# Gate and up of three feed-forward blocks as Strassen's seven block products

### What does this kernel compute?

```python
def _swiglu(x, w_gate, w_up, w_down):
    return (jax.nn.silu(x @ w_gate) * (x @ w_up)) @ w_down
...
    for i in range(DEPTH):
        h = _swiglu(x, ffn1_w_gate[i], ffn1_w_up[i], ffn1_w_down[i])
        x = _layer_norm(ALPHA * x + MACARON_WEIGHT * h, ln_gain[i, 0], ln_bias[i, 0])
...
        x = _layer_norm(ALPHA * x + m, ln_gain[i, 1], ln_bias[i, 1])
        h = _swiglu(x, ffn2_w_gate[i], ffn2_w_up[i], ffn2_w_down[i])
        x = _layer_norm(ALPHA * x + MACARON_WEIGHT * h, ln_gain[i, 2], ln_bias[i, 2])
```

### Which lines change?

FFN 0 stays as it was. In FFNs 1, 2 and 3 the first four chunks stay plain, and the other 18 (`COMBINED`) are each computed as the 2x2 block product of weights (2 row blocks of 512, 2 column blocks of 128) and activations (2 feature blocks of 512, 2 token halves of 256), in Strassen's form with seven block products (Winograd's variant, with shared sums). Each product is 4 k-tiles by 3 matmuls of 128x256, 84 in all. Four sums of activations (`T1` to `T4`) are made once per FFN; four sums of weights are made per chunk on VectorE, three in a new buffer `w_sum` that lies over `wl`, the fourth over a block of `w_raw`. ScalarE makes the seven high parts; the remainders of the three sums in `w_sum` are made on VectorE, the other four on GpSimd, which makes no high part for these chunks. The products are joined with five additions of 128x256 on VectorE, three of which TensorE then adds to in PSUM. The loops of these three FFNs are unrolled.

```diff
+PLAIN = 4
+BLOCK = KT // 2
+UNITS = 7
+COMBINED = FT - PLAIN
...
+        with ExitStack() as own:
+            self.w_sum = sb("w_sum", [P, 2, 8 * 256], ctx=own)
         self.wl = sb("wl", [P, 2, 8 * 256], F32R)
...
+    def pool_units(self, pool, c):
+        s, (st, n) = self.s, self.combined[c]
+        for u, src in ((0, self.raw_block(c, 0, 0)), (4, self.raw_block(c, 0, 1)), (5, self.raw_block(c, 1, 1)), (6, self.raw_block(c, 1, 0))):
+            pool.wait_ge(s["unit_hi"].sem, st.at("unit_hi", UNITS * n + u + 1))
+            s["w_lo"].up(pool.tensor_tensor(self.unit(self.wl, st, u), src, self.unit(self.wh, st, u).bitcast(F32), ALU.subtract))
...
+    def pe_multiply(self, st, u, region, xs, first):
+        hi, lo = self.unit(self.wh, st, u), self.unit(self.wl, st, u)
+        xh, xl = xs
+        for k in range(BLOCK):
+            for q, (a, b) in enumerate(((hi, xh), (hi, xl), (lo, xh))):
+                mm = self.nc.tensor.matmul(region, a[:, k], b[:, k], start=first and k == 0 and q == 0, stop=k == BLOCK - 1 and q == 2,
+                                           skip_group_check=not first)
+        return mm
+
+    def pe_products(self, pe, st, n):
+
+        s, c, bank = self.s, st.chunk0 + PLAIN + n, self.first_bank(n)
+        ra, rc, rd, rb = (self.ps[:, bank + b, 0:HALF] for b in range(4))
...
+        self.wait_chunk(pe, c, 0)
+        s["multiplied"].up(self.pe_multiply(st, 0, ra, self.x_block(0, 0), True))
+        pe.wait_ge(s["unit_lo"].sem, st.at("unit_lo", 3 * n + 1))
...
+        s["multiplied"].up(self.pe_multiply(st, 1, rb, self.t_parts("T2"), True))
+        pe.wait_ge(s["unit_lo"].sem, st.at("unit_lo", 3 * n + 2))
+        s["multiplied"].up(self.pe_multiply(st, 2, rd, self.t_parts("T3"), True))
+        pe.wait_ge(s["unit_lo"].sem, st.at("unit_lo", 3 * n + 3))
+        s["acc"].up(self.pe_multiply(st, 3, rc, self.t_parts("T1"), True))
+        self.wait_chunk(pe, c, 1)
+        pe.wait_ge(s["joined"].sem, st.at("joined", 5 * n + 1))
+        s["multiplied"].up(self.pe_multiply(st, 4, ra, self.x_block(1, 0), False))
+        self.wait_chunk(pe, c, 2)
+        pe.wait_ge(s["joined"].sem, st.at("joined", 5 * n + 2))
...
+        s["multiplied"].up(self.pe_multiply(st, 5, rd, self.t_parts("T4"), False))
+        self.wait_chunk(pe, c, 3)
+        pe.wait_ge(s["joined"].sem, st.at("joined", 5 * n + 3))
+        s["acc"].up(self.pe_multiply(st, 6, rc, self.x_block(1, 1), False))
...
+    def dve_blend(self, dve, st, n):
+
+        s, v, c = self.s, self.nc.vector, st.chunk0 + PLAIN + n
+        s1, s2, s3 = (self.unit(self.w_sum, st, u) for u in (3, 1, 2))
+        self.wait_units_free(dve, st, n, 0)
+        self.wait_landed(dve, c, 0)
+        self.wait_landed(dve, c, 1)
+        s["blended"].up(v.tensor_tensor(s1, self.raw_block(c, 1, 0), self.raw_block(c, 1, 1), ALU.add))
+        dve.wait_ge(s["blended"].sem, st.at("blended", 4 * n + 1))
+        s["blended"].up(v.tensor_tensor(s2, s1, self.raw_block(c, 0, 0), ALU.subtract))
+        s["blended"].up(v.tensor_tensor(s3, self.raw_block(c, 0, 0), self.raw_block(c, 1, 0), ALU.subtract))
+
+    def dve_blend_last(self, dve, st, n):
+        s, c = self.s, st.chunk0 + PLAIN + n
+        s2 = self.unit(self.w_sum, st, 1)
+        dve.wait_ge(s["blended"].sem, st.at("blended", 4 * n + 3))
+        s["blended"].up(self.nc.vector.tensor_tensor(self.raw_block(c, 1, 0), self.raw_block(c, 0, 1), s2, ALU.subtract))
+
+    def dve_unit_low(self, dve, st, n, u):
+        s = self.s
+        dve.wait_ge(s["unit_hi"].sem, st.at("unit_hi", UNITS * n + u + 1))
+        dve.wait_ge(s["blended"].sem, st.at("blended", 4 * n + 4))
+        s["unit_lo"].up(self.nc.vector.tensor_tensor(self.unit(self.wl, st, u), self.unit(self.w_sum, st, u), self.unit(self.wh, st, u).bitcast(F32), ALU.subtract))
...
+        if step == 0:
+            dve.wait_ge(s["multiplied"].sem, done(2))
+            dve.wait_ge(s["first_out"].sem, st.at("first_out", n + 1))
+            ins = v.tensor_tensor(u2, u2, rb, ALU.add)
+        elif step == 1:
+            dve.wait_ge(s["multiplied"].sem, done(3))
+            dve.wait_ge(s["joined"].sem, st.at("joined", 5 * n + 1))
+            ins = v.tensor_tensor(u3, u2, rd, ALU.add)
+        elif step == 2:
+            dve.wait_ge(s["acc"].sem, self.acc(c, 0))
+            dve.wait_ge(s["joined"].sem, st.at("joined", 5 * n + 2))
+            ins = v.tensor_tensor(rb, u3, rc, ALU.add)
+        elif step == 3:
+            dve.wait_ge(s["multiplied"].sem, done(5))
+            ins = v.tensor_tensor(rd, u2, rd, ALU.add)
+        else:
+            dve.wait_ge(s["acc"].sem, self.acc(c, 1))
+            ins = v.tensor_tensor(rc, u2, rc, ALU.add)
+        s["joined"].up(ins)
...
+        for n in range(COMBINED):
+            more = n + 1 < COMBINED
+            self.dve_join(dve, st, n, 0)
+            self.dve_join(dve, st, n, 1)
+            if pending is not None:
+                self.dve_hidden_low(dve, st, pending)
+                pending = None
+            if more:
+                self.dve_blend(dve, st, n + 1)
+            self.dve_join(dve, st, n, 2)
+            if more:
+                self.dve_blend_last(dve, st, n + 1)
+                self.dve_unit_low(dve, st, n + 1, 1)
+            self.dve_join(dve, st, n, 3)
+            if more:
+                self.dve_unit_low(dve, st, n + 1, 2)
+                self.dve_unit_low(dve, st, n + 1, 3)
+            self.dve_join(dve, st, n, 4)
+            if n % 2:
+                pending = (PLAIN + n) // 2
+                self.dve_hidden_product(dve, st, pending)
+        self.dve_hidden_low(dve, st, pending)
```

More of the change, by code:

```diff
@@ L156 @@
 LOG_EXP = "natural_log_exp_and_others"
+PLAIN = 4
+BLOCK = KT // 2
+UNITS = 7
+COMBINED = FT - PLAIN
+SEVEN = dict(t_full=4, t_hi=4, t_low=4, blended=4 * COMBINED, unit_hi=UNITS * COMBINED, unit_lo=3 * COMBINED,
+             multiplied=5 * COMBINED, joined=5 * COMBINED, first_out=COMBINED)
 FFN = dict(gate_act=FT, hid=FT, hid_hi=FT, hid_lo=FT, z_ready=KT + 2)
@@ L279, in plan @@
         self.stages, self.segments, chunk = [], [], 0
+        self.combined, self.after_combined = {}, set()
         base = dict(PRIMED)
@@ L284, in plan @@
             self.stages[-1].index_in_kind = sum(o.kind == kind for o in self.stages) - 1
+            if self.seven(kind, index):
+                for n in range(COMBINED):
+                    self.combined[chunk + PLAIN + n] = (self.stages[-1], n)
+                self.after_combined.add(chunk + FT)
             for count, loads in segs:
@@ L292, in plan, with seven @@
         self.chunks = chunk
+    @staticmethod
+    def seven(kind, index):
+        return kind == "ffn" and index > 0
     def describe(self, kind):
@@ L359, in split @@
         def split(c, turn, slot, parts, i):
+            if isinstance(c, int) and c in self.combined:
+                self.pool_units(pool, c)
+                return
             n = sum(part[2] * part[4] for part in parts)
@@ L363, in split @@
             pool.wait_ge(self.landed[slot][0], turn * 16 + 16)
-            pool.wait_ge(s["acc"].sem, 2 * c + 2)
+            pool.wait_ge(s["acc"].sem, 2 * c + (3 if isinstance(c, int) and c in self.after_combined else 2))
             parts = [slice(q * n // 4, (q + 1) * n // 4) for q in range(4)]
@@ L674, in wait_complete @@
         if st.per["x_ready"] >= KT:
-            dve.wait_ge(self.s["x_ready"].sem, st.at("x_ready", m + 1))
+            dve.wait_ge(self.s["x_ready"].sem, st.at("x_ready", KT if self.seven(st.kind, st.index) else m + 1))
     def dve_tail(self, dve, st, m, h, out_done, residue):
@@ L698, in act_complete @@
         u = self.ln_of(norm.kind, norm.index)[0]
-        for m in range(KT):
+        for m in (0, 4, 1, 5, 2, 6, 3, 7) if self.seven(st.kind, st.index) else range(KT):
             act.wait_ge(self.s["acts"].sem, st.at("acts", 0))
@@ L740, in tile @@
                 s["x_ready"].up(nc.scalar.activation(x, x, ACT.Identity, bias=bias))
-        self.act_complete(act, st)
+        if not self.seven(st.kind, st.index):
+            self.act_complete(act, st)
         for m in range(WHOLE):
@@ L1075, in stage_ffn @@
             norm.update(xh_ready=0, acts=0, x_ready=3 * KT)
+        if self.seven("ffn", n):
+            pairs = [self.halves(w, 0, KT, (256 * i, 0), 256) for i in range(FT // 2) for w in (g, u)]
+            down = []
+            for mp in range(4):
+                k0 = 0
+                for k in DOWN_PARTS:
+                    down.append(self.halves(d, k0, k, (256 * mp, 0), 256))
+                    k0 += k
+            return add(FFN, SEVEN, norm), [(1, pairs), (1, down)]
         return add(FFN, norm), [(FT // 2, pairs), (2, down)]
@@ L1082, in memory_ffn @@
         self.after_hidden = self.nc.sbuf_base
-        self.ada_raw = (self.sb("ada_raw", [P, 2, ADA_GROUP], F32, own), self.stats)
+        with ExitStack() as first:
```

(218 more changed lines are left out.)

15 lines of the change are left out of this document (13 added, 2 removed).

### Where does the old version spend its time?

The page is one execution under the profiler, slowest core; times in us unless marked ns, Lnnn a source line. Parts: engine busy times, 40 slices in busy tenths (PEclk is TensorE's granted clock), DMA queues, the critical chain, the costliest instruction groups (busy, mean ns, idle before and its releaser), DMA issues.

```text
span 3394.2 us, 48899 instructions
## 1 busy us (share of the span) xinstructions
PE 3336.1 (98%) x18812; PEld 2767.5 (82%) x18812; DVE 1502.4 (44%) x2307; ACT 804.0 (24%) x1416; POOL 2517.2 (74%) x2204
## 2 busy tenths in 40 slices
PE   9999999999999999999999999999999999999998
PEld 7888878888888888888887888887778788777887
DVE  6662562112311143444446113356756525776643
ACT  2110232110211122222233211131432323233322
POOL 9998787888788877666664888857666785756675
PEclk9999999999999999999999999999999999999999
DMA  6653223222223222212211233233222323222222
GB/s 222 195 191 114 74 87 95 91 96 94 92 91 98 91 98 88 75 63 75 75 63 63 87 99 98 92 94 92 69 75 60 90 82 100 90 69 69 66 84 75
DMA packets 325724, 315.70 MB, mean 93 GB/s; under 512 B 16785, under 2 KB 307121, under 8 KB 325297
## 3 DMA queue, kind: packets, MB, share of 16 engines
q1 hardware_dynamic: 304864, 276.86, 26.0%
q10 hardware_dynamic: 20688, 36.44, 3.3%
HBM read 306.44 MB, written 2.10 MB: 91 GB/s over the span
## 4 chain that ended last, share of the span: by engine, by line
PE 47%; issue 26%; POOL 21%; DVE 4%; ACT 1%; POOLq 0%; ACTq 0%; DMA 0%; DVEq 0%; SPq 0%
PE ps L1913 21%; POOL wh L371 14%; POOL wl L375 7%; PE ps L409 6%; PE ps L1560 4%; PE ps L620 3%; PE ps L1954 2%; PE ps L594 1%; PE ps L2493 1%; PE ps L1467 1%; PE ps L1437 1%; PE ps L2265 1%; PE ps L1450 1%; PE ps L914 1%; PE ps L2294 1%
## 5 line engine op out<-in xcount | busy, mean ns | idle before, releaser
L371 POOL TENSOR_TENSOR wh<-w_raw,zero 128x512 fp32r<-128x512 f32 (+2 forms) x1100 | 1157.1, 1062 | 848.1 <-PE ps L1913 341.1
L375 POOL TENSOR_TENSOR wl<-w_raw,wh 128x512 fp32r<-128x512 f32 (+2 forms) x1100 | 1417.0, 1298 | 0.0
L409 PE MATMUL ps<-xh,wh 128*128 128x512 f32 x1536 | 601.0, 391 | 5.4 <-POOL wl L375 4.1
L409 PE MATMUL ps<-xh,wl 128*128 128x512 f32 x1536 | 598.3, 390 | 0.0
L409 PE MATMUL ps<-xl,wh 128*128 128x512 f32 x1536 | 598.3, 390 | 0.0
L1913 PE MATMUL ps<-xh,wh 128*128 128x512 f32 x1056 | 436.0, 413 | 4.8 <-POOL wl L375 2.9
L1913 PE MATMUL ps<-xh,wl 128*128 128x512 f32 x1056 | 413.0, 391 | 0.0
L1913 PE MATMUL ps<-xl,wh 128*128 128x512 f32 x1056 | 412.9, 391 | 0.0
L409 PEld LDWEIGHTS ps<-xh,wh 128*128 128x128 f32 x1536 | 288.5, 188 | 69.6 <-POOL wl L375 7.2
L409 PEld LDWEIGHTS ps<-xl,wh 128*128 128x128 f32 x1536 | 288.5, 188 | 59.9 <-issue 1.0
L409 PEld LDWEIGHTS ps<-xh,wl 128*128 128x128 f32 x1536 | 288.5, 188 | 59.8
(11 more groups left out here) (375 smaller groups left out, 5895.4 us busy)
## 6 DMA issues: line engine op xcount, KB each, us to landing
w_raw<-in_w_in SPq DMA_DIRECT2D x120, 512.0 KB, 3.9
w_raw<-in_ffn_w_gate SPq DMA_DIRECT2D x88, 512.0 KB, 4.5
w_raw<-in_ffn_w_up SPq DMA_DIRECT2D x88, 512.0 KB, 4.7
w_raw<-in_attn_w_qkv SPq DMA_DIRECT2D x72, 512.0 KB, 4.3
w_raw<-in_ffn_w_down SPq DMA_DIRECT2D x64, 512.0 KB, 3.5
ada_raw<-in_ada_w ACTq DMA_DIRECT2D x24, 512.0 KB, 3.8
stats<-in_ada_w ACTq DMA_DIRECT2D x24, 512.0 KB, 3.7
w_raw<-in_ffn_w_down SPq DMA_DIRECT2D x32, 384.0 KB, 3.9
```

What stands on the lines that cost most here:

```text
L371: done.append(s["w_hi"].up(pool.tensor_tensor(hi[:, parts[q]], raw[:, parts[q]], zero, ALU.subtract)))
L375: s["w_lo"].up(pool.tensor_tensor(lo[:, parts[q]], raw[:, parts[q]], hi[:, parts[q]].bitcast(F32), ALU.subtract))
L409: mm = self.nc.tensor.matmul(out, a[:, slot, w], b(t), start=start and t == order[0] and q == 0, stop=stop and t == order[-1] and q == 2)
```

### How fast was the old version?

| | before |
|---|---|
| time, median of 3 | 3397.17 us (3395.87 to 3398.52) |
| span of the profiled execution | 3394.2 us |
| TensorE (PE) busy | 3336.1 us, 98% |
| weight loads (PEld) busy | 2767.5 us, 82% |
| GpSimd (POOL) busy | 2517.2 us, 74% |
| VectorE (DVE) busy | 1502.4 us, 44% |
| ScalarE (ACT) busy | 804.0 us, 24% |
| chain that ended last | PE 47%, issue 26%, POOL 21%, DVE 4%, ACT 1% |

### What was predicted before the run?

TensorE was taken to set the pace, at least 10.1 us per combined chunk, but in a cycle with a delayed VectorE: 0.6 us more per chunk, 32 us in all, giving 3428 us, between 3368 and 3475.

### What happened to the run time?

Run time went up by 1.4%.

| | before | after |
|---|---|---|
| time, median | 3396.76 us (4 runs, 3395.87 to 3398.52) | 3444.28 us (4 runs, 3441.09 to 3445.86) |
| ratio | | 1.0137, 95% interval 1.0124 to 1.0150 |
| span of the profiled execution | 3394.2 us | 3444.1 us |

The account below looks back on a forecast made before the run.

Parts of the forecast that it names:

- The ceiling: Combined gate and up chunks: TensorE needs at least 10.1 us instead of 10.9, so at most 0.8 us times 54 chunks, 43 us.
- The hold of VectorE by GpSimd: Combined chunks: VectorE's all-SBUF operations wait for GpSimd's remainders, one on weight sums, one on VectorE's remainders, about 2.3 us.
- The third join comes 1 us too late in most chunks: Combined chunks: the join the seventh product waits for, behind three weight sums, was put 1 us late around the VectorE-TensorE cycle.
- VectorE is behind by another 1.3 us where hidden tiles are finished: Combined chunks finishing hidden tiles: VectorE lags a further 1.3 us, giving 23 us for a pair against 21.8 before.
- The term of 0.6 us per chunk: Combined chunks: a pair takes 23 us against 21.8 before, so 0.6 us more per chunk, 32 us in all.
- The activation sums hide behind the four plain chunks: Start of each FFN: the activation sums were to be hidden by the four plain chunks, with no time added.

### Why was the prediction right, and where it was not?

The forecast was slower, 3428 us, in a range that held the measured 3444.28 us. The direction and one mechanism were right; the terms were placed wrongly.

**The main cause.** In 51 of the 54 combined chunks TensorE stood about 1 us in front of the seventh product, for a join of partial results that VectorE did only after three weight sums, one of which took 1.74 us instead of 0.69 because GpSimd was working on its remainder. That made the chunk 11.10 us long instead of 10.08 and used up the whole saving of the seven products (0.8 us per chunk against 10.88 us before). Moving the join ahead of the sums, and nothing else, gave 3393.0 us; shortening GpSimd's remainders to an eighth, and nothing else, gave 3392.0 us; the changed kernel took 3444.3. With either, the kernel is level with before (0.1% faster), so this wait decides between no change and 1.4% slower. That it is then only level, and not 43 us faster, is due to the 40 us that the change costs where the seven-product form begins and ends.

**The ceiling held.** From half-width matmuls 0.12 us apart the prediction took 10.1 us per chunk at best, 43 us in all. The chunk measured 10.08 us once its wait was gone.

**The hold of VectorE by GpSimd held.** The prediction estimated it from sums that had taken 1.42 us in place of 0.69, and it was there: the second weight sum took 1.74 us, and 0.69 us in most chunks once GpSimd's remainder was held back. The Trainium skill, page "SBUF — State Buffer", section "Who interferes with whom", also says that issue order decides which of the two engines blocks. The traces agree: the second weight sum starts 0.11 us after GpSimd's remainder and is the one that waits, and at the entry of each FFN, where both have work in a row, both wait (GpSimd 2.02 us for a high part of 1.04, VectorE 2.30 us for an operation of 128x1024 that took 1.23 us undisturbed).

**"The third join comes 1 us too late in most chunks" held:** 1.02 us per chunk (11.10 against 10.08), in 51 of 54. The prediction gives no working for this 1 us, so how close it came may be luck.

**"VectorE is behind by another 1.3 us where hidden tiles are finished" failed.** With this step the loop came to 11.5 us per chunk, 32 us more in all. In the trace VectorE is idle for 1.0 us before the second join in 51 of 54 chunks, and the chunks take 11.10 us, those with hidden tiles too. The estimate let GpSimd's second remainder fall on VectorE's own; in fact TensorE's wait moves GpSimd's later remainders almost wholly behind VectorE's, into work with an operand in PSUM, which took no longer for it. The term of 0.6 us per chunk measured 0.22 (11.10 against 10.88), and 2.9 us per FFN over all 18 chunks, 9 us in the kernel.

**"The activation sums hide behind the four plain chunks" failed.** Their results were in time, but the prediction looked only at who needs them, not at whom they hold. GpSimd has 9.3 us of work in a 10.9 us chunk there, and with operations of 2 us on SBUF alone beside it in VectorE it took 13.9 us. The stretch of two plain chunks went from 21.8 to 27.8 us in FFN 1, 18 us in three FFNs. Put alone into the kernel before, the same work made it 25.5 us slower and GpSimd as slow as here. But TensorE's stall there ended with a silu on ScalarE, queued behind the activations' high parts, which does not hold it in the changed kernel. So the step failed for certain; that GpSimd's delay is what costs the 18 us is read from the waits in the trace of the changed kernel, and no run takes it away. A fifth of the idle time there (0.8 of 4.4 us in FFN 1) belongs to the first weight sums.

**The exit was not in the sum at all.** Both weight slots hold units until the last chunk's fourth product, so the first down chunk was split too late: 5.0 us idle and then 2.8 us more in the down projection (1.4 us in FFN 3), with the granted clock at its lower level, 22 us in three FFNs. Letting TensorE take that chunk by quarters gave back 9.9 us, nearly all of it in FFNs 1 and 2.

So the sum was 32 us, all in the loop, where 9 us were measured, and 40 us at the ends, where none were counted. The range held since it was wide and since the two errors largely cancelled, 23 us too much in the loop and 40 us too little at the ends, not since the sum was right.

### What carries over to other kernels?

When work moves from TensorE to VectorE, look first for operations with all inputs in SBUF that run beside GpSimd, and add their meetings to both engines; moving one meeting may only create the next, as it did here, so shorten the work or take the join that TensorE needs ahead of it. In VectorE's in-order queue place first what the busiest engine waits for: one moved line was worth 51 us. A stage of another form pays twice at its borders, once where its preparation meets the old work and once where its buffers come free too late for the next; count both before the gain per chunk.

### What did the hardware show beyond expectation?

In each stall of TensorE of 5 to 6 us the granted clock fell to 1.2 GHz before the stall was over and stayed there for 6.8 us, three times in the changed kernel and three times in the kernel with the activation sums alone. Between 3.3 and 5.8 us of it were work. In the latter kernel the chunks behind each stall took 1.6 to 2.8 us longer than before, half of the time worked at the lower level. At the entries of the changed kernel, with stalls of 2.5 us, it fell in FFN 2 alone, for 3.4 us. The regular waits of 1 us in each combined chunk did not bring it down: in the 198.8 us of FFN 1's combined chunks it was 1.00.

Half-width matmuls cost more than half: 0.12 us against 0.226 us, so a form with 12.5% fewer columns saved 7.4% of TensorE's time (10.08 against 10.88 us). The Trainium skill, page "TensorE: Matmul & The Clock Gate", section "Back-to-back issue gap", gives 262 and 518 cycles between isolated matmuls of 256 and 512 columns; an estimate from these figures at 2.4 GHz is 0.109 and 0.216 us. The measured distances are about 0.01 us longer in both cases, and the measurement decides.
